# Eight-core decoder layer: block 1's norm in block 0's down phase, w_down loaded in steps

### What does this kernel compute?

```python
def layer(x, c, ...):
    mod = (jax.nn.silu(c) @ w_ada + b_ada)[:, None, :]
    sh1, sc1, g1, sh2, sc2, g2 = jnp.split(mod, N_MOD, axis=-1)
    h = rmsnorm(x, norm1_g) * (1 + sc1) + sh1
    m, gla_new, conv_new = mixer(h, ...)      # input projection, GLA and conv3, output projection
    x = x + g1 * m
    h = rmsnorm(x, norm2_g) * (1 + sc2) + sh2
    f = jnp.square(jax.nn.relu(h @ w_up)) @ w_down   # 1024 -> 4096 -> 1024
    x = x + g2 * f
    return x, gla_new, conv_new
# y = rmsnorm(x, final_g)
```

### What does the change do?

Block 1's norm alone is moved: its squares stand ahead of the first two down outputs of block 0, its sum over partitions behind the third, Ln and Exp at the fourth, scaling and bias at the last four, two chunks each. The norms of blocks 2 to 5 stay where they were. The first three w_down pieces are issued behind the last w_up piece in stage 9, each as its place comes free; the other five follow the output projection, and the wait for the load of block 1's x1 (s_x1) ahead of w_down is gone.

```diff
--- before.py
+++ after.py
@@ -622,10 +622,12 @@
                     up(b, f)
                     if f == 1 and b:
                         fss(b - 1)
-                    if f == 29 and b < 5:
+                    if f == 29 and 0 < b < 5:
                         n2ss(b + 1)
                 for j in range(8):
                     down(b, j)
+                    if b == 0 and j == 2:
+                        n2ss(1)
             fss(5)
 
 
@@ -842,12 +844,21 @@
                     relu(b, f)
                     if f == 2 and b:
                         fln(b - 1)
-                    if 20 <= f < 28 and b < 5:
+                    if 20 <= f < 28 and 0 < b < 5:
                         sq2(b + 1, f - 20)
-                    if f == 30 and b < 5:
+                    if f == 30 and 0 < b < 5:
                         n2ln(b + 1)
                 for j in range(8):
-                    if b < 5 and j < 4:
+                    if b == 0:
+                        if j < 2:
+                            for kc in range(4 * j, 4 * j + 4):
+                                sq2(1, kc)
+                        elif j == 3:
+                            n2ln(1)
+                        elif j >= 4:
+                            bias2(1, 2 * j - 8)
+                            bias2(1, 2 * j - 7)
+                    elif b < 5 and j < 4:
                         bias2(b + 1, 2 * j)
                         bias2(b + 1, 2 * j + 1)
                     sqf(b, j)
@@ -1171,7 +1182,10 @@
                     if b and 4 <= f < 12:
                         yf(b - 1, f - 4)
                 for j in range(8):
-                    if b < 5 and j < 4:
+                    if b == 0 and j >= 4:
+                        n2m(1, 2 * j - 8)
+                        n2m(1, 2 * j - 7)
+                    if 0 < b < 5 and j < 4:
                         n2m(b + 1, 2 * j)
                         n2m(b + 1, 2 * j + 1)
                     res(b, j)
@@ -1284,6 +1298,10 @@
 
             def upload(p):
                 e.dma_start(out=upl[p], in_=w_up[p]).then_inc(sem("s_w%d" % p if p < 6 else "s_up%d" % p), 16)
+
+            def download(j):
+                o = D0 + j * 8192 if j < 6 else WO0 + (j - 6) * 8192
+                e.dma_start(out=fl(o, 4096, BF16), in_=w_down[j]).then_inc(sem("s_dn%d" % j), 16)
 
             for q in range(4):
                 ada(q)
@@ -1323,6 +1341,15 @@
                     if n == 9:
                         e.wait_ge(sem("s_st7"), 32)
                         upload(7)
+                        e.wait_ge(sem("d_sr"), 18)
+                        e.wait_ge(sem("d_k"), 9)
+                        download(0)
+                        e.wait_ge(sem("p_att"), 17)
+                        e.wait_ge(sem("d_z"), 72)
+                        e.wait_ge(sem("q_tail"), 8)
+                        download(1)
+                        e.wait_ge(sem("p_o"), 17)
+                        download(2)
                 if n == 8:
                     for i in range(3, 7):
                         add2(0, i)
@@ -1371,10 +1398,8 @@
                     upload(6)
                 if n == 9:
                     e.wait_ge(sem("p_out"), 36)
-                    e.wait_ge(sem("s_x1"), 32)
-                    for j in range(8):
-                        o = D0 + j * 8192 if j < 6 else WO0 + (j - 6) * 8192
-                        e.dma_start(out=fl(o, 4096, BF16), in_=w_down[j]).then_inc(sem("s_dn%d" % j), 16)
+                    for j in range(3, 8):
+                        download(j)
             for b in range(NMB):
                 if b < 5:
                     for i in range(7):
```

### What did one profiled run look like?

How to read it: one execution, slowest core, us unless ns; L and a number is a source line. 1 busy time by engine, 2 the same in 40 slices (tenths; PEclk the granted TensorE clock), 3 DMA queues, 4 the chain that set the end, 5 groups by cost and what they waited for, 6 DMA issues and landing times.

```text
span 895.7 us, 16923 instructions; the slowest of 8 cores (887.8 to 895.7 us)
## 1 busy us (share of the span) xinstructions
PE 805.2 (90%) x6111; PEld 559.1 (62%) x6120; DVE 394.9 (44%) x827; ACT 315.4 (35%) x624; POOL 226.4 (25%) x254
## 2 busy tenths in 40 slices
PE   0266999999998999799799999999999999999995
PEld 0135788878776777556455656565656565666884
DVE  0106558467567583844321642263235315451622
ACT  1022534335355343642421452244225313421421
POOL 4412443442543544301411021102201110201001
PEclk9989999999999999999999999999999999999998
DMA  9999783474222404896894300040004000200201
GB/s 155 207 207 170 125 175 68 116 141 143 95 62 84 143 2 101 136 194 162 135 168 77 127 17 1 0 142 1 1 3 139 2 1 35 84 1 1 72 2 47
DMA packets 31265, 79.34 MB, mean 89 GB/s; under 512 B 2112, under 2 KB 24400, under 8 KB 25552
## 3 DMA queue, kind: packets, MB, share of 16 engines
q0 software_dynamic: 5328, 37.78, 25.5%
q1 hardware_dynamic: 25856, 40.49, 13.6%
HBM read 95.92 MB, written 20.12 MB: 130 GB/s over the span
## 4 chain that ended last, share of the span: by engine, by line
PE 73%; DMA 11%; DVE 5%; issue 4%; ACT 3%; POOL 2%; another core or an unknown queue 1%; DVEq 0%; POOLq 0%; ACTq 0%; SPq 0%
PE pb L508 24%; PE pb L526 23%; PE pb L269 12%; PE pb L443 5%; DMA mem<-w_down 5%; DMA mem<-w_in 5%; PE pb L308 3%; PE pb L406 1%; DMA mem<-x1d 1%; PE pb L339 1%; DVE mem L1024 1%; PE pb L282 1%; DVE mem L877 1%; PE pb L536 1%
## 5 line engine op out<-in xcount | busy, mean ns | idle before, releaser
L508 PE MATMUL pb<-mem 128*128 128x384 bf16 (+1 forms) x1536 | 242.8, 320 | 4.3 <-DVE mem L1060 4.3
L526 PE MATMUL pb<-mem 128*128 128x384 bf16 (+1 forms) x1536 | 237.4, 317 | 2.4 <-DMA mem<-w_down 2.4
L508 PEld LDWEIGHTS pb<-mem 128*128 128x128 bf16 x1536 | 151.1, 99 | 95.0 <-issue 11.1
L526 PEld LDWEIGHTS pb<-mem 128*128 128x128 bf16 x1536 | 150.1, 98 | 88.8 <-issue 3.5
L269 PE MATMUL pb<-mem 128*128 128x256 bf16 (+1 forms) x1440 | 162.6, 274 | 12.3 <-DMA mem<-w_in 10.5
L1060 DVE SCALAR_TENSOR_TENSOR mem<-pb,mem 128x384 bf16<-128x384 f32 (+1 forms) x192 | 102.1, 535 | 132.9 <-ACT mem L682 132.7
L269 PEld LDWEIGHTS pb<-mem 128*128 128x128 bf16 x1440 | 137.2, 101 | 36.2 <-issue 19.6
L682 ACT ACTIVATE mem<-pb 128x384 f32<-128x384 f32 (+1 forms) x192 | 89.8, 471 | 129.8 <-PE pb L508 116.5
L1072 DVE SCALAR_TENSOR_TENSOR mem<-pb,mem 128x384 f32<-128x384 f32 x40 | 24.7, 618 | 154.4 <-PE pb L526 154.4
L689 ACT ACTIVATE mem<-mem 128x384 f32<-128x384 f32 (+1 forms) x48 | 24.2, 505 | 187.1 <-DVE mem L1072 161.6
L1279 POOL TENSOR_TENSOR mem<-mem 128x384 f32<-128x384 f32 (+1 forms) x36 | 29.9, 830 | 149.4 <-ACT mem L689 149.4
(11 more groups left out here) (119 smaller groups left out, 692.9 us busy)
## 6 DMA issues: line engine op xcount, KB each, us to landing
mem<-w_ada POOLq DMA_DIRECT2D x12, 1024.0 KB, 16.7
mem<-xpT SPq DMA_DIRECT2D x8, 1024.0 KB, 10.9
x1d<-mem SPq DMA_DIRECT2D x16, 512.0 KB, 3.7
mem<-w_up POOLq DMA_DIRECT2D x8, 1024.0 KB, 14.1
mem<-w_down POOLq DMA_DIRECT2D x8, 1024.0 KB, 31.8
mem<-x1d SPq DMA_DIRECT2D x5, 1536.0 KB, 7.1
yT<-mem SPq DMA_DIRECT2D x10, 768.0 KB, 3.6
mem<-w_in POOLq DMA_DIRECT2D x6, 1024.0 KB, 62.7
```

What stands on the lines that cost most here:

```text
L508: ins = e.matmul(pbs[f % 4][:, 0:T], lhsT=w[:, kc, :], rhs=h2T[b % 2][:, kc, 0:T], start=(kc == 0), stop=(kc == 7))
L526: ins = e.matmul(pbs[4 + g % 3][:, 0:T], lhsT=w[:, k, :], rhs=aT[:, k, 0:T], start=(k == 0), stop=(k == 31))
```

### How fast was the old version?

| what | value |
|---|---|
| runs timed | 900.16, 1007.24, 1021.46 us |
| profiled execution, its own time | 897.27 us |
| its span, slowest core (all cores) | 895.7 us (887.8 to 895.7) |
| mean granted TensorE clock by core | 0.979 to 0.989 |
| busy: TensorE, VectorE, ScalarE, GpSimd | 90%, 44%, 35%, 25% |
| chain that ended last | TensorE 73%, DMA 11%, VectorE 5%, issue 4% |
| up matmuls, L508 | 242.8 us in 1536, idle before 4.3 us |
| down matmuls, L526 | 237.4 us in 1536, idle before 2.4 us |

### What did the forecast say?

TensorE, 90% busy, was taken to bound the kernel from there to the end. Gains of 7.3 + 2.4 less 0.7 make 9.0 us, counted as 8: from 900 to 892 us, between 885 and 900.

### Did it help?

New time over old: 1.029, so slower.

The changed kernel takes 924.11 us (median of nine runs, 921.4 to 925.9) against 896 to 900 us in the undisturbed runs of the kernel before; the ratio to the kernel before is 1.029, 95% interval 1.027 to 1.031: slower by 2.9%. Comparisons leave out the runs in which a die's cores ran at a lower granted clock, and for the one experiment where every run had such cores, only the undisturbed cores are read.

A forecast was written before the change was run, and what follows sets the result against it.

The forecast's parts named there:

- the up phase lost 7.3 us to ScalarE's order of work: Up phase, 425 to 440 us: a norm square between two relus waits for x1, starving TensorE; 7.3 us to win.
- the norm fits into the down phase: Down phase: each output takes 5.2 us of TensorE; the last scaling is done some 3 us before the next up phase.
- the w_down loads should end near 460 us and their 2.4 us go: Down phase: loads begin near 405 instead of 427 us, last piece wanted at about 472; TensorE's 2.4 us loss goes.
- three more issues on GpSimd cost 0.7 us at the output projection: Last output projection: new issues delay GpSimd's last gating products, which it waits for; a cost of about 0.7 us.
- Sum: 7.3 + 2.4 - 0.7 = 9.0 us: Whole kernel: up-phase gain plus w_down gain minus GpSimd's delay gives 9.0 us, counted as 8 for the other cores.
- The way to the other side: x1 load beside saturated w_down queue lands past 450 us, holds TensorE some 12 us: 904 us; slower by over 2%: 2%.

The follow-up runs named there:

- the one experiment where every run had such cores: Changed kernel with block 1's norm back in the up phase, its early w_down loads kept; undisturbed cores 931 to 938 us, ratio about 1.05.

### Why was the prediction wrong?

It forecast 892 us (885 to 900) with 94% for no change beyond 2%; measured were 924.1 us, slower by 2.9%. The main cause is that w_down's eight pieces, issued at 401 to 414 us, hold up the store of the mixer's last block and so the load of block 1's x1 that follows it. The DMA engines move one packet of the store for each of w_down's (1,056 against 1,167), so the store took 53.3 us to land instead of 2.9, and TensorE stood 35.9 us. Putting back the one wait for x1 ahead of the last five pieces brought the kernel to 895 to 898 us, level with or a little under the 898 to 899 us of the kernel before.

- **That the up phase lost 7.3 us to ScalarE's order of work** was right. With the norm moved, the 16 up outputs run without a gap in 21 us. But the kernel's time did not fall by as much: with the norm moved and w_down loaded as before it took 896.1 us in one run, 2 to 3 us less than the kernel before, as the down phase, which starts earlier, waited 7.6 us for w_down instead of 2.4. The fastest run of any of these kernels took 895.3 us, so 892 us was not reached.
- **That the norm fits into the down phase** was right: with the norm moved and w_down loaded as before, TensorE waited 0 us at the norm's sum.
- **That the w_down loads should end near 460 us and their 2.4 us go** was right within 4 us: the DMA engines' share falls from 0.83 (462 to 464 us) to 0.07 (464 to 466 us), and no wait for w_down is left.
- **That three more issues on GpSimd cost 0.7 us at the output projection** was of the right order: the output projection waited 0 us for them on the slowest core of the changed kernel, 1.2 us on that of the kernel with the wait put back.
- **"Sum: 7.3 + 2.4 - 0.7 = 9.0 us" is the step that failed.** It lacks a term. The diff takes away the wait for x1 ahead of w_down, and the prediction read it as a wait that only delayed w_down. It also kept the DMA engines free for the store and the load, which landed in 2.9 and 8.5 us with no w_down issued yet; with w_down beside it the store alone took 53.3 us. The missing term is 35.9 us of waiting and 2.4 us at a lower clock behind it.
- **The way to the other side was seen, but too small and in the wrong transfer.** It let the x1 load run beside the w_down queue and land late, past 450 us, at a price of 12 us and a time of 904 us, and gave 2% to slower by over 2%. The price fits the landing: from x1's landing to the norm's sum it takes 9.3 us, and TensorE was ready at 447.2 us. But x1 landed at 473.9 us. The load, once issued, took its 8.6 us; it was issued at 465.3 us, because the store ahead of it was late. The trace of before held the warning: beside w_up's loads the store one stage earlier took 23.3 us from issue to landing.
- **The clock behind the new wait**, which the sum doesn't have either, is a small part: TensorE stood for 35.9 us, the granted clock fell from 1.00 to 0.50, and the 160 down matmuls after the wait took 27.7 us, where the rate at the full clock gives 26.0 us.

Loading w_down early without moving the norm cost 42 us instead of 27, so the norm's move was a help and not a cause. Holding the last five pieces only until the store had landed gave 910.4 and 910.6 us: the load then took 25.6 us, so about half of the harm can come through the load alone. It was spared the rest because it was issued 0.5 us ahead of the five pieces, and 633 of its 1,040 packets passed before w_down's had begun to move; behind that it was 250 against 250. Storing in 4 KB packets cut the store from 53.3 to 20.2 us and left the time at 922.9 us, because the load, next in line, then took 39.6 us. What stays open is the small remainder: the 64 turns come to 49 us and the store took 53.3, and with a quarter of the packets it took 20.2 us where 15 were expected.

### What carries over to other kernels?

A wait ahead of a bulk load may be what keeps the DMA engines free for a short transfer on the critical path: before removing it, list every transfer that is issued in the new window, count its packets per engine, and multiply by the time of one bulk packet. Here that was 64 x 0.71 us for a megabyte that takes 3 us alone. The product holds for a bulk queue that is already moving; packets that pass before it starts are nearly free. Larger packets help one such transfer, but the next in the series then meets what is left of the bulk; issue the bulk behind the last urgent one. And follow the whole chain behind a freed place, here store, then load, then squares, then sum, not only its last link.

### What did the runs show of the hardware?

- Two DMA queues of a core shared the engines by packets, not by bytes: 1,167 packets of about 7 KB on average against 1,056 of 1 KB in 56 us, 92.7% of the engines' time against 6.7%.
- The sharing starts only when both queues have packets to move: of a load issued 0.5 us ahead of five w_down pieces, 633 packets passed in the first 6 us against 5 of w_down's, and later 250 against 250 in 12 us.
- A quarter of the packets for the same bytes: 20.2 instead of 53.3 us to landing beside the same queue.
- A store (53.3 us instead of 2.9) and a load (25.6 us instead of 8.6) are both held up.
- "Another core or an unknown queue" in the chain was the core's own store; the waits of SyncE's queue named it.
